# Seeding the banks of a seven-product block multiplication by ScalarE copies in a hybrid decoder's ConvFFN

**Profile.** How to read it: one execution, slowest core, us unless ns; L and a number is a source line. 1 busy time by engine, 2 the same in 40 slices (tenths; PEclk the granted TensorE clock), 3 DMA queues, 4 the chain that set the end, 5 groups by cost and what they waited for, 6 DMA issues and landing times. The chain is left out here.

```text
span 2943.1 us, 47014 instructions
## 1 busy us (share of the span) xinstructions
PE 2791.7 (95%) x17306; PEld 2661.1 (90%) x17306; DVE 2033.4 (69%) x3338; ACT 1320.3 (45%) x2362; POOL 475.3 (16%) x663
## 2 busy tenths in 40 slices
PE   8999999999999999999799999989999988999997
PEld 8888898989998899999799999879999987999996
DVE  4222267676767577878878887876777777677775
ACT  4222235454555455555444444453444435444553
POOL 2111112111111122222100010030000004111112
PEclk9999999999999999999899999989999998999998
DMA  5643366556555387776443333434333333433333
GB/s 181 211 135 126 113 193 200 170 183 226 184 160 160 111 261 255 262 252 206 157 162 121 122 120 123 134 116 159 112 119 119 112 118 121 157 108 108 116 104 74
DMA packets 310323, 454.06 MB, mean 154 GB/s; under 512 B 43538, under 2 KB 190546, under 8 KB 310098
## 3 DMA queue, kind: packets, MB, share of 16 engines
q1 hardware_dynamic: 307986, 450.94, 47.7%
q10 hardware_dynamic: 2112, 0.13, 0.0%
HBM read 346.12 MB, written 105.88 MB: 154 GB/s over the span
## 5 line engine op out<-in xcount | busy, mean ns | idle before, releaser
L2297 PE MATMUL f_ps<-f_xt,f_wh 128*128 128x348 f32 (+1 forms) x3696 | 675.8, 325 | 53.8 <-DVE both_high L2645 41.1
L2378 ACT ACTIVATE f_wh<-both_high 128x512 fp32r<-128x512 f32 (+1 forms) x766 | 461.5, 618 | 562.0 <-PE f_ps L2301 497.5
L2297 PEld LDWEIGHTS f_ps<-f_xt,f_wh 128*128 128x128 f32 x3696 | 606.2, 191 | 66.8 <-DVE both_high L2645 51.9
L2557 DVE TENSOR_TENSOR f_wl<-both_high,f_wh 128x512 fp32r<-128x512 f32 (+1 forms) x766 | 544.1, 719 | 148.5 <-ACT f_wh L2378 144.5
L2297 PE MATMUL f_ps<-f_gbuf,f_wh 128*128 128x348 f32 (+1 forms) x2112 | 387.7, 324 | 21.7 <-DVE both_low L2780 21.7
L2301 PE MATMUL f_ps<-f_xt,f_wl 128*128 128x348 f32 (+1 forms) x1848 | 370.5, 322 | 0.0
L2297 PEld LDWEIGHTS f_ps<-f_gbuf,f_wh 128*128 128x128 f32 x2112 | 346.6, 190 | 26.3 <-DVE both_low L2780 26.1
L2301 PEld LDWEIGHTS f_ps<-f_xt,f_wl 128*128 128x128 f32 x1848 | 309.4, 190 | 0.0
L829 PE MATMUL pp<-gxh,gwh 128*128 128x416 f32 x792 | 291.2, 368 | 1.4 <-DVE gxl L778 1.3
L829 PE MATMUL pp<-gxh,gwl 128*128 128x416 f32 x792 | 279.6, 353 | 0.0
L829 PE MATMUL pp<-gxl,gwh 128*128 128x416 f32 x792 | 278.5, 352 | 0.0
(11 more groups left out here) (339 smaller groups left out, 4392.6 us busy)
## 6 DMA issues: line engine op xcount, KB each, us to landing
both_high<-in_w_up SPq DMA_DIRECT2D x220, 256.0 KB, 3.3
both_high<-up_sums SPq DMA_DIRECT2D x176, 256.0 KB, 2.7
both_low<-in_w_gate SPq DMA_DIRECT2D x80, 512.0 KB, 4.7
up_sums<-both_high SPq DMA_DIRECT2D x88, 256.0 KB, 2.1
both_high<-in_w_br SPq DMA_DIRECT2D x40, 512.0 KB, 4.9
both_high<-in_w_out SPq DMA_DIRECT2D x40, 512.0 KB, 4.3
gate_rows<-gsgo SPq DMA_DIRECT2D x98, 208.0 KB, 3.4
both_high<-in_w_dn SPq DMA_DIRECT2D x72, 256.0 KB, 3.1
```

The costliest lines, as they stand in the source:

```text
L2297: pe.matmul(out, cut(wh, k), x(k), start=(start and k == 0 and x is xhi), stop=False, skip_group_check=not start or not stop)
L2378: act.activation(ring_slot(wh, e, w), src, ACT.Copy).then_inc(ev("w_hi"), 1)
L2557: dve.tensor_tensor(ring_slot(wl, e, w), src, ring_slot(wh, e, w).bitcast(F32), ALU.subtract).then_inc(ev("w_lo"), 1)
```

**Timings so far.**

| what | value |
|---|---|
| measured time, median of 3 | 2948.42 us (2946.77 to 2948.99) |
| the profiled execution | 2945.48 us, span 2943.1 us |
| PE / DVE / ACT / POOL busy in the span | 95% / 69% / 45% / 16% |
| PE busy from 1300 to 1700 us | 370.52 of 400 us |
| PE waiting for L2645 from 1400 to 1950, to 2450, to 2943 us | 19.9 us (12 times), 4.4 (3), 16.8 (16) |
| PE waiting for the down additions, L2780 | 21.7 us, 15 times |
| PE waiting for L2633 (operands of pair 0) | 9.7 us, once |
| PE waiting for ACT L2481 (norm totals) | 4.0 us, 3 times |
| DVE L2639, L2645, L2665 at 128x348, mean of one | 515, 514, 517 ns |
| second pieces of pair 2 (128x32): ACT L2451, DVE L2674 | 400, 246 ns |

**Computes.**

```python
mixed = ga * (h_m @ w_a) + gb * (h_a @ w_b)
x = x + mixed @ w_out
# conv_ffn, on rmsnorm(x, g_ffn):
u = xn @ w_up                          # 1024 -> 2 x 2816, 2048 + 32 tokens
c = b_conv + sum(w_conv[tap] * ext[:, tap:tap + S] for tap in range(3))
a, g = split(c, 2)
h = gelu(a) * g
x = x + h @ w_down                     # 2816 -> 1024
y = rmsnorm(x, g_final)
```

**Change tried.** The seven products are reordered, and the recombination changes its engines. ScalarE copies the bank of product 0 into bank 1, where product 2 then accumulates; bank 1 then goes to bank 3 for products 4 and 6 and, negated, to bank 4 for product 5. ScalarE also takes the copies for c12 and of product 1. VectorE keeps one subtraction (c22) and one addition (c21). A function that would seed down products is there too, but with SEEDED = 6 no down product meets its condition (there are six groups, 0 to 5), so all of them are still added by VectorE. The down products use banks 5 to 7, and 7 is shared with the norm totals. The block operands lie by inner tile instead of high and low apart, and the first of them are prepared one output product earlier. The first output product of a span takes the low weight parts of its first six inner tiles before the last two inner tiles. The norm totals of a pair are taken two products later, and the residuals come back in two halves.

```diff
-PRODUCTS = (("a11", "b11", 0), ("s2", "t2", 1), ("s3", "t3", 2), ("s1", "t1", 3), ("a12", "b21", 0), ("a22", "t4", 2), ("s4", "b22", 3))
+PRODUCTS = (("a11", "b11", 0), ("s3", "t3", 2), ("s2", "t2", 1), ("a12", "b21", 0), ("s1", "t1", 3), ("a22", "t4", 4), ("s4", "b22", 3))
+SEEDED = 6
+FRESH, LAST_IN = (0, 1), (2, 3, 5, 6)
...
-            mine = [4 + (d + s) % BANKS_D for s in range(2)]
+            mine = [5 + (d + s) % BANKS_D for s in range(2)]
...
-            steps = (("c12", "taps1"), ("taps0",), ("product", "high"), ("low",))
+            steps = (("c12", "taps1"), ("taps0", "product"), ("high", "low"))
...
+def seeded(v):
+    kind, p, i = PLAN[v]
+    return kind == "down" and p < END and i // KT >= SEEDED
...
-    xth = xt[:, 0:XT].rearrange("p (j k t) -> p j k t", j=7, k=4)
-    xtl = xt[:, XT:2 * XT].rearrange("p (j k t) -> p j k t", j=7, k=4)
+    xtk = xt.rearrange("p (k x j t) -> p x j k t", k=4, x=2, j=7)
+    xth, xtl = xtk[:, 0], xtk[:, 1]
...
-    prep_at = {AT["out", SPANS - 1, 1]: (0, 0), AT["out", SPANS - 1, 2]: (0, 1), AT["out", SPANS - 1, 4]: (0, 2), AT["out", SPANS - 1, 5]: (0, 3)}
+    prep_at = {AT["out", SPANS - 1, 0]: (0, 0), AT["out", SPANS - 1, 2]: (0, 1), AT["out", SPANS - 1, 3]: (0, 2), AT["out", SPANS - 1, 5]: (0, 3)}
...
-    fin_sum = {AT["q", FT * p + 1, 4]: p - 1 for p in range(1, PAIRS)}
+    fin_sum = {AT["q", FT * p + 1, 6]: p - 1 for p in range(1, PAIRS)}
...
+    # TensorE: product(..., last=2) for the first output product of a span
+            for lo, hi in ((0, K - last), (K - last, K)):
+                ...
...
                 elif i == 1:
-                    wait(pe, "v_ready", n)
+                    wait(pe, "q7_ready", n)
                 elif i == 2:
-                    wait(pe, "c21_ready", n)
-                elif i == 3:
-                    wait(pe, "c12_ready", n)
+                    wait(pe, "b_seeded", n + 1)
                 elif i == 4:
-                    wait(pe, "a_ready", n + 1)
+                    wait(pe, "d_seeded", n + 1)
                 elif i == 5:
-                    wait(pe, "u3_ready", n + 1)
-                else:
+                    wait(pe, "e_seeded", n + 1)
+                elif i == 6:
                     wait(pe, "c22_ready", n + 1)
...
-        def first_copy(n):
...
+        def first_seed(n):
+            w = WIDTH[pair_of(n)]
             act.wait_ge(ev("mm_done"), group_done(n, 0))
...
+            act.activation(ps[1][:, 0:w], ps[0][:, 0:w], ACT.Copy).then_inc(ev("b_seeded"), 1)
+
+        def seventh(n):
+            w = WIDTH[pair_of(n)]
+            act.wait_ge(ev("mm_done"), group_done(n, 1))
+            wait(act, "c21_ready", n)
+            act.activation(value[:, 0:w], ps[2][:, 0:w], ACT.Copy).then_inc(ev("q7_ready"), 1)
+
+        def next_seeds(n):
+            w = WIDTH[pair_of(n)]
+            act.wait_ge(ev("mm_done"), group_done(n, 2))
+            wait(act, "c12_ready", n)
...
+            act.activation(ps[3][:, 0:w], ps[1][:, 0:w], ACT.Copy).then_inc(ev("d_seeded"), 1)
+            wait(act, "c21_ready", n)
+            act.activation(ps[4][:, 0:w], ps[1][:, 0:w], ACT.Copy, scale=-1.0).then_inc(ev("e_seeded"), 1)
...
+        def c12(n):
+            act.wait_ge(ev("mm_done"), group_done(n, 6))
+            wait(act, "conv0", n)
+            wait(act, "tail_ready", 2 * n)
+            for t, f in pieces(pair_of(n), u[0], 1):
+                ins = act.activation(t, f(ps[3]), ACT.Copy)
+            ins.then_inc(ev("c12_ready"), 1)
...
             # ScalarE's order in product i of tile b, behind the weight copies
-            if kind == "q" and i == 1:
-                first_copy(b)
-            if kind == "q" and i == 5:
-                c11(b)
+            if kind == "q":
+                if i == 1:
+                    first_seed(b)
+                elif i == 2:
+                    seventh(b)
+                elif i == 3:
+                    next_seeds(b)
+                elif i == 4:
+                    c11(b)
             for name, n in post.get(v, ()):
+                if name == "c12":
+                    c12(n)
+            for name, n in post.get(v, ()):
+                if name == "taps1":
+                    scaled(n, 1)
                 if name == "taps0":
                     scaled(n, 0)
                 if name == "product":
                     gelu(n)
                 if name == "high":
                     g_high(n)
-            if kind == "q" and i == 6:
-                scaled(b, 1)
...
-        def difference(n):
...
-        def third(n):
...
+        def c22(n):
+            dve.wait_ge(ev("mm_done"), group_done(n, 4))
+            dve.wait_ge(ev("q7_ready"), n + 1)
...
+                ins = dve.tensor_tensor(t, f(value), f(ps[3]), ALU.subtract)
...
         def c21(n):
             dve.wait_ge(ev("mm_done"), group_done(n, 5))
-            dve.wait_ge(ev("v_ready"), n + 1)
             for t, f in pieces(pair_of(n), u[1], 0):
-                ins = dve.tensor_tensor(t, f(ps[2]), f(value), ALU.add)
+                ins = dve.tensor_tensor(t, f(ps[4]), f(value), ALU.add)
...
-        def c12(n):
...
             if kind == "q":
-                if i == 2:
-                    difference(b)
-                elif i == 3:
-                    third(b)
-                elif i == 4:
+                if i == 5:
                     c22(b)
                 elif i == 6:
                     c21(b)
```

More of the change, by code:

```diff
@@ L1779 @@
 BANKS_C, BANKS_D = 6, 3
[L1782 removed]
+STAT = 7
+SEEDED = 6
+PRODUCTS = (("a11", "b11", 0), ("s3", "t3", 2), ("s2", "t2", 1), ("a12", "b21", 0), ("s1", "t1", 3), ("a22", "t4", 4), ("s4", "b22", 3))
+SUM_ORDER = (1, 3, 2, 4)
+FRESH, LAST_IN = (0, 1), (2, 3, 5, 6)
 NQ = len(PRODUCTS)
@@ L1888, in posts @@
     return out
+def seeded(v):
+    kind, p, i = PLAN[v]
+    return kind == "down" and p < END and i // KT >= SEEDED
+SEEDS = [(v, s) for v in range(len(PLAN)) if seeded(v) for s in range(2)]
+SEED_AT = {x: i for i, x in enumerate(SEEDS)}
+SEEDED_AT = {}
+for _v in range(len(PLAN)):
+    if seeded(_v):
+        for _s in range(2):
+            _w = _v - 1 if _s else _v - 2
+            _w = (_w, 0) if _s else (_w, 1)
+            SEEDED_AT.setdefault(_w, []).append((_v, _s))
 def ahead_of_ffn(scratch):
@@ L1923, in ffn_phase @@
         es = lambda n, s, d=F32: early.enter_context(nc.sbuf_tensor(n, s, d))
+        es("f_gap", [P, 2 * XT - KT * TB * 3 - 2 * TB * (KT - 1)])
+        xspan = [k8(low[:, 0:KT * TB]), es("f_xspan", [P, KT, TB])]
         hh, hl = es("f_hh", [P, KT, TB], F32R), es("f_hl", [P, KT, TB], F32R)
         gates_in_sb = es("f_gates", [P, KT - 1, 2 * TB])
-        xspan = [k8(low[:, 0:KT * TB]), es("f_xspan", [P, KT, TB])]
-        es("f_gap", [P, 2 * XT - KT * TB * 3 - 2 * TB * (KT - 1)])
         mh, ml = es("f_mh", [P, KT, TB], F32R), es("f_ml", [P, KT, TB], F32R)
@@ L1967, in role_event @@
         return f"in_{name}", 16 * (n + 1 - (FT if name in ("s1", "s2", "s4") else 0))
-    ps = [pb(f"f_ps{i}", [P, 512]) for i in range(7)]
-    stp = pb("f_st", [P, 512])
+    ps = [pb(f"f_ps{i}", [P, 512]) for i in range(8)]
+    stp = ps[STAT]
     block = ctx.enter_context(nc.Block())
@@ L1998, in ffn_phase @@
     pair_of = lambda n: n // FT
+    sum_done = lambda n, w: 4 * n + SUM_ORDER.index(w) + 1
     tile_of = lambda n: TILE[n % FT]
@@ L2051, in ffn_phase @@
     ring_slot = lambda t, e, w=QUAD: t[:, QUAD * (e % RING):QUAD * (e % RING) + w]
-    prep_at = {AT["out", SPANS - 1, 1]: (0, 0), AT["out", SPANS - 1, 2]: (0, 1), AT["out", SPANS - 1, 4]: (0, 2), AT["out", SPANS - 1, 5]: (0, 3)}
+    prep_at = {AT["out", SPANS - 1, 0]: (0, 0), AT["out", SPANS - 1, 2]: (0, 1), AT["out", SPANS - 1, 3]: (0, 2), AT["out", SPANS - 1, 5]: (0, 3)}
     for _p in range(1, PAIRS):
-        for _k, _i in enumerate((KT * 4 + 3, KT * 4 + 5, KT * 4 + 7, KT * 5 + 2)):
+        for _k, _i in enumerate((KT * 4 + 3, KT * 4 + 5, KT * 4 + 7, KT * 5 + 1)):
             prep_at[AT["down", _p - 1, _i]] = (_p, _k)
@@ L2061, in ffn_phase @@
     for _n in range(FT):
-        for _j, _which in ((1, (1, 2)), (2, (3,)), (6, (4,))):
+        for _j, _which in ((1, (1, 3)), (2, (2,)), (6, (4,))):
             e = QC[_n][_j]
@@ L2077, in ffn_phase @@
             fin_sq.setdefault(AT["q", _n + x // 2 // NQ, x // 2 % NQ], []).append((_p - 1, x))
-        for k, (g, j) in enumerate(((2, 0), (2, 2), (2, 4), (2, 6), (3, 0), (3, 2), (3, 4), (3, 6))):
+        for k, (g, j) in enumerate(((2, 2), (2, 4), (2, 5), (3, 0), (3, 1), (3, 3), (3, 4), (3, 6))):
             fin_y[AT["q", _n + g, j]] = (_p - 1, k)
-    fin_sum = {AT["q", FT * p + 1, 4]: p - 1 for p in range(1, PAIRS)}
-    fin_root = {AT["q", FT * p + 1, 5]: p - 1 for p in range(1, PAIRS)}
-    fin_invert = {AT["q", FT * p + 1, 6]: p - 1 for p in range(1, PAIRS)}
+    fin_sum = {AT["q", FT * p + 1, 6]: p - 1 for p in range(1, PAIRS)}
+    fin_root = {AT["q", FT * p + 2, 0]: p - 1 for p in range(1, PAIRS)}
```

(151 more changed lines are left out.)

6 lines of the change are left out of this document (3 added, 3 removed).

**Effect.** The edit hardly moved the run time (+0.42%).

The median went from 2946.84 us (5 runs) to 2957.03 us (5 runs, 2953.24 to 2963.1): the ratio over all runs is put at 1.0042, with a 95% interval of 1.0028 to 1.0056 (the two medians alone give 1.0035), so the kernel became slower by 0.4%. The profiled execution after took 2956.26 us with a span of 2954.1 us, 11.0 us more than the span before.

What follows compares the result with a forecast made beforehand. The prediction took TensorE to bound the FFN stage, at 1.91 us per product of twelve matmuls. Plus 17 us of waits and minus 23 of gains made minus 6, so 2942 us was forecast, with a range of 2910 to 2970.

Steps and rivals of the forecast that it cites:

- 3 us back forecast: Down products: down groups with less backlog were to give back about 3 of 21.7 us.
- 17 more for the waits: Up products: TensorE's waits for the seed copy were to total 58 us in place of 41, so plus 17.
- 9 for the norm totals: Up products: the two inner norm totals, waited for later, were to give back about 9 of 14.7 us.
- the term for the start: Before the up stage: about 5 of 9.7 us from earlier operands, about 6 of 8.4 from first output products.
- The wait of one tile in pair 1: Fifth up product, behind gelu and the seed copy: 0.55 us in 17 of 22 tiles, 9 us in pair 1.
- the old wait: Up products: TensorE's wait for VectorE's line 2645, 41.1 us in all, 4.4 in pair 1, set against the new waits.
- the forecast gain of 6 us: Up products of pair 0: waits of some 14 us with its weight sums, against 19.9 before.
- A wait of about 2 us a tile: Up products of pair 2: second pieces put 1.5 us into the chain, waits about 35 us against 16.8 before.
- The earlier operands: Start of the up stage: operands prepared earlier were to give back about 5 of 9.7 us of waits.
- the first output product of a span of tokens: Output products: no longer stopped by its last low parts, it was to give back about 6 of 8.4 us.

**Why the prediction was wrong.**

The prediction named the mechanism that made the kernel slower, but took its cost to be covered by what the other parts bring back: 2942 us forecast, 2957 us measured, slower by 0.42% where a gain of 0.2% was expected. Its sum came to −6 us; the span of the profiled execution grew by 11. Of the 17 us between, 9 lie in the down products (3 us back forecast, 6.2 more measured) and 8 in the up products (17 more for the waits less 9 for the norm totals forecast, 15.7 more measured). These are the terms that failed; the term for the start came out.

**The main cause of the longer time is a loop through ScalarE's queue that the change closes.** The fifth product of an up tile now needs a seed copy that ScalarE issues behind the previous tile's gelu, and that gelu ends a path of c12 copy, scaling of half 1, four taps, a weight split. TensorE waited 45.3 us in 50 places for that copy. With the scaling of half 1 alone put back to the end of its own tile, seeds and all else unchanged, the kernel took 2928.7 us: 28 us less than with the whole change and 18 less than before it, and the wait fell to 19.1 us. With the seeds alone moved ahead of the weight copy it took 2946.0 us and the wait fell to 13.0. So it is mainly not the extra copies that cost the time but where the work in front of them stands.

**The wait of one tile in pair 1 was sized rightly; what was subtracted for the old wait was not.** The prediction put gelu at 6.5 us and the end of the seed at 8.2 us behind the previous tile's last product, and the wait at 0.55 us in each of the 17 tiles of a pair that directly follow another tile (the chained ones). Counted from the tile's first product, gelu came at 6.5, the seed ended at 8.2 and the fifth product came 0.56 us late. (The 6.7 us that it gives for gelu in the kernel before is 6.6 from its row; nothing hangs on it.) It left out that the product behind the wait also takes 0.10 us longer, so that a chained tile grew by 0.66. And it set the whole wait for VectorE's old subtraction at line 2645 against this, 4.4 us in pair 1, as if that came from the same tiles. Before the change an ordinary chained tile of pair 1 waited for nothing (13.39 us, seven products of 1.91). The longest wait there, 3.5 us, comes with the reciprocal of the norm total: VectorE has no idle time listed between the two rows. On VectorE and on PE, in the kernel before:

```profile
1963.89 4.50 DVE L2697 RECIPROCAL f_nrm<-f_nrm 128x696 f32<-128x696 f32 x1
```

```profile
1977.90 2.69 PE L2297 MATMUL f_ps<-f_xt,f_wh 128*128 128x348 f32 x8 [3.53 <-DVE both_high L2645]
```

That stayed: after the change TensorE waits 9.7 us in four places for c22 (line 2734), up to 4.4 us. On VectorE, in the kernel after, the reciprocal stands in front of the operations that lead to c22:

```profile
1959.41 4.49 DVE L2772 RECIPROCAL f_nrm<-f_nrm 128x696 f32<-128x696 f32 x1
```

and the product that needs c22, on PE:

```profile
1969.61 2.69 PE L2323 MATMUL f_ps<-f_xt,f_wh 128*128 128x348 f32 x8 [3.94 <-DVE both_high L2734]
```

So the up products of pair 1 grew by 10.1 us and not by about 5.

**In pair 0 the forecast gain of 6 us did not come.** The up products took 324.4 us before and 324.5 after. The sum treated the weight sums as load alone; they also stand in the path. In the new product order the weight copy that ScalarE makes during the fourth product waits for two sums on VectorE, and the seed stands behind that copy. On ACT in the kernel after, pair 0:

```profile
1631.85 0.79 ACT L2533 ACTIVATE both_high<-both_high 128x696 f32<-128x696 f32 x1 [1.45 <-DVE both_high L2753]
1633.25 0.63 ACT L2410 ACTIVATE f_wh<-both_high 128x512 fp32r<-128x512 f32 x1 [0.61 <-DVE both_high L2671]
1633.78 0.44 ACT L2484 ACTIVATE f_ps<-f_ps 128x348 f32<-128x348 f32 x1
```

A tile delayed by the load of VectorE became a tile delayed by the loop, with almost the same time: the three chained tiles of a group took 14.75, 15.13 and 13.75 us before and 14.79, 14.79 and 14.08 after. Once the scaling was put back, the same stage shortened by 7.8 us.

**In pair 2 the chain was over-sized.** A wait of about 2 us a tile was forecast (0.55 and 1.5 for the second pieces); the fifth product came 1.48 us late. The second pieces of the scaling and of the taps overlap their neighbours in part (a scaling of both pieces takes 1.23 us, not 0.93 plus 0.40). The kernel before had waited about 1 us a tile there already, so that the groups of four tiles grew by 1.7 to 2.1 us, and the stage as a whole by 5.5 us, against 18 forecast before the norm total is counted. This miss went the other way and hid part of the rest.

**The down groups had the wrong sign.** About 3 us back were forecast; they took 6.2 us more. The change does the taps of half 0 and the product in one step of a down group, and the additions that free the three banks wait behind both. With those steps put apart again and nothing else, the kernel took 2948.0 us, 9 us less, a down group of pair 2 took 30.24 us instead of 31.24, and all down groups together 4.5 us less than before the change. So the term left out the bundling.

**The start brought about what two terms of the sum promised together.** The earlier operands (5 us) and the first output product of a span of tokens (6 us) were forecast at 11. The first up product began 11.0 us sooner, and 9.9 of that went away when these two places alone were put back. The first output product acted in every span. By its wait in the last span, on PE before and after, 7.8 us had been gained:

```profile
1373.39 0.46 PE L2297 MATMUL f_ps<-f_mh,f_wh 128*128 128x416 f32 x1 [1.85 <-DVE f_ml L2595]
```

```profile
1365.63 0.46 PE L2323 MATMUL f_ps<-f_mh,f_wh 128*128 128x416 f32 x1 [1.48 <-DVE f_ml L2688]
```

The listed wait for the last low parts fell by less, from 8.4 to 5.9 us. From one of these products to the next it took 77.3, 75.7 and 77.2 us before and 74.3 to 74.4 after. In the first and the last of the three the granted clock, over the 10 us around the wait of 1.85 us (from 1140 and from 1293 us), was 0.83 before, so in part at the lower level (1.2 GHz); in the second (from 1218 us), and in all three after, it was 1.00. The wait for the operands fell from 9.7 to 6.7 us, 3 of the 5 forecast.

**The norm totals gave less than the 9 us forecast.** Each total is two matmuls. Taken later, the first no longer waits long for GpSimd (10.7 us before, 2.6 after, all of it in the last pair), but the second still waits for ScalarE to empty the bank, 8.2 us after and 4.0 before: 14.7 us became 10.8. No run undid this part alone.

The stages add up: −11.0 at the start, +15.7 in the up products, +6.2 in the down products, together the 11 us of the two spans.

**What to carry to other kernels.**

When work moves from a loaded engine to a freer one, draw the path around one iteration with the queue order of every engine in it and compare its length with the iteration of the bottleneck; ScalarE was busy 48% of the time here and still set the pace, by the order of its queue. A wait that a change is to remove has to be split by place first: only the part that repeats in every tile belongs to the tile's path, and a single long wait beside a 4.5 us reciprocal does not. Where several parts change together, undo them one at a time: here one small reordering cost 28 us and another 9, and they hid an early start of 11 us. With the first undone the kernel was 0.6% faster than before; of the 15.5 us between the two profiled executions, 12 were gained ahead of the first up product and 11 in the up products, and 7.5 lost in the down products.

**What the runs showed of the hardware.**

A ScalarE copy of 128x348 from one bank to another took as long as one from a bank to SBUF: 442 ns (line 2484) against 442 (line 2474), and for a second pair 445 (line 2468) against 445 (line 2493); the negated second copy from the same bank (line 2486), right behind the first, took 407.

```profile
L2484 ACT ACTIVATE f_ps<-f_ps 128x348 f32<-128x348 f32 x44 | 19.4, 442 | 0.0
L2474 ACT ACTIVATE both_high<-f_ps 128x348 f32<-128x348 f32 x44 | 19.4, 442 | 0.0
L2486 ACT ACTIVATE f_ps<-f_ps 128x348 f32<-128x348 f32 x44 | 17.9, 407 | 0.0
```

These are groups by line of ACT from 1400 us on, in the kernel after: busy us and the mean ns of one. The Trainium skill, in "PSUM — Partial Sum Buffer", section "Specifications (TRN2)", says that ScalarE writes faster to PSUM than to SBUF; at this size no difference shows, and the measured numbers decide.

The listed wait of a matmul understates what a late operand costs. The fifth product of the tile in pair 1 has 0.40 us of idle time listed and starts 0.56 us late: the profile models the end of the matmuls before it at 2143.34 us, while at the spacing of 1.91 us it would have started at 2143.18. With the product behind it, which took 2.01 us, the tile lost 0.66.
